# The first norm's factor moved behind the products, in a two-layer kernel on one core

## The chip, the core and the metric

One NeuronCore of a Trainium2 chip runs the whole kernel. TensorE multiplies matrices, VectorE, ScalarE and GpSimd work on elements, and DMA queues (SyncE's, ScalarE's and GpSimd's own) bring data from HBM. The metric is the device time of one launch in microseconds (us).

## The reference, cut to what matters

Two transformer layers over 256 tokens of width 1024, in float32. The change touches the first layer's mixer up to the sum of its two branches.

```python
def rms_norm(x, g):
    y = xf * lax.rsqrt(jnp.mean(xf * xf, axis=-1, keepdims=True) + RMS_EPS)
    return (y * g.astype(jnp.float32)).astype(x.dtype)
...
hn = rms_norm(h, norm_mix_pre[l])
p = hn @ w_in[l]
p_rw, p_ret, g_rw, g_ret = _split(p, IN_SIZES)
# rwkv7_mixer:  p = p + (token_shift(p) - p) * mu
# retention_mixer: q, k, v, g = _split(p, RET_SIZES)
merged = (jax.nn.sigmoid(g_rw) * (y_rw @ w_branch_rw[l])
          + jax.nn.sigmoid(g_ret) * (y_ret @ w_branch_ret[l]))
h = h + rms_norm(merged @ w_out[l], norm_mix_post[l])
```

The factor of a norm, rsqrt(mean of squares), belongs to a token, and the product with `w_in` sums over features, so the factor may be applied before or after the product.

## The kernel before, in words

All weights stream once from HBM in **units** of 1 MB (128 partitions x 2048 numbers). SyncE's queue loads unit u into slot u % 4 of `w_raw` as soon as the unit that held the slot has been used (`load`). A unit is split into two float32r parts: ScalarE writes the high part `w_hi` (`split`, L1410) and VectorE the low part `w_lo`, raw minus high (`split`, L1850). The activations are split in the same way (`x_hi`, `x_lo`), and TensorE sums three products for each tile: high x high, low x high, high x low. ScalarE and VectorE each run their splits two to three units ahead of TensorE, at places that are written into their programs (`ahead`); the order of the instructions on every engine is the order of the code, and semaphores alone tie the engines together.

**The start.** The token rows `x` land in `resid` in two halves of 128 tokens. ScalarE squares them with a sum (`squares`, L1443), VectorE adds (`sum_squares`, L1879), GpSimd raises to -0.5 (`rsqrt`, L486), VectorE multiplies the rows by the factor into `xn` (L1891), TensorE turns `xn` (L767), ScalarE takes the high part out of PSUM with the norm's weights as scale (`turned_hi`, L1509), VectorE the low part (`turned_lo`, L1897). Before and behind the turning TensorE multiplies the identity by itself 5 and 8 times (`keep_busy`, L724). The first unit's high part is written by VectorE (L1908). The first unit's products are L823 (high) and L828 (low); those of later units are L612.

**Units "rw" 0 to 6.** ScalarE copies a unit's result into `psh` (`rw_copy`, L1530 and L1527), and VectorE mixes it with the token before (`shift_mix`, L1988 and L1990) into `pm`. Behind the last of them ScalarE needs three function tables for a sine, a tanh and a sigmoid (L1536, L1568, L1569), and TensorE's next work outside the units, `low_rank` (L844), waits for that sigmoid.

**Units "ret" 0 to 11 and "gates" (counted on as j = 12 to 19).** `WEAVE` lays quarters of these units between the small products of the recurrent mixer and the retention mixer (`fill`). ScalarE evacuates them (`behind`, with `block_copy`, L1541, for j below 12, and a sigmoid, L1561, into `sig_rw` and `sig_ret` for j = 12 to 19). Near the end the mask multiplies the scores (`sco`, L2210) behind the multiply `qd_f` (L2203), TensorE multiplies `sco` with the values (L1091), VectorE normalises into `sg_rm` (L2233, L2237), and TensorE turns that (L1107). Two more units go through the branch of the first mixer and four through that of the second, where VectorE multiplies with `sig_rw` and `sig_ret`.

Of the kernel before, what the change touches and what calls it, by code (L numbers as in the profile page):

```python
# [28 lines left out]
P = 128  # L29
T = 256  # L30
# [24 lines left out]
for _name, _n in STREAM:  # L55
# [8 lines left out]
    "gm_sq": ("rw_init", 1), "gm_v": ("rw_lora", 2), "gm_var": ("rw_css", 2), "gm_wt": ("rw_sums", 2),  # L64
# [101 lines left out]
def two_layers(nc, io, out):  # L166
# [21 lines left out]
    with ctx:  # L188
# [39 lines left out]
        posf = sb("posf", [P, 2, NHALF], F32, m1)  # L228
        posi = sb("posi", [P, NHALF], I32, m1)
# [19 lines left out]
        omka = sb("omka", [P, 4], F32, rb)  # L249
        knorm = norm_s[:, 32:64].rearrange("p (k n) -> p k n", n=16)  # L250
# [158 lines left out]
        def _(sp):  # L409
            for m in range(NHALF):  # L410
                sp.dma_start(resid[:, m, :], x_d[m * P:(m + 1) * P, :]).then_inc(S(f"x_landed{m}"), 16)
            sp.dma_start(ident, kc[:, 0, :]).then_inc(S("ident_landed"), 16)
            sp.dma_start(cols[:, :], io["cols"]).then_inc(S("cols_landed"), 16)
# [57 lines left out]
        def _(pool):  # L471
# [24 lines left out]
            norm(0)  # L496
# [30 lines left out]

            pool.wait_ge(S("rw_done"), 1)
# [5 lines left out]
                               ALU.mult).then_inc(S("ret_kd"), 1)  # L534
            pool.wait_ge(S("ret_done"), 2)
# [72 lines left out]
        def _(pe):  # L608
# [150 lines left out]
            def norm(n):  # L759

                for m in range(NHALF):
                    if m == (n > 0):
                        keep_busy(BUSY[n][0], 4)
                    for k in range(KD):
                        if k % 4 == 0:
                            pe.wait_ge(S("norm_xn"), 4 * n + 2 * m + k // 4 + 1)
                        tr = pe.transpose(pb[k // 2][:, k % 2 * T + m * P:k % 2 * T + (m + 1) * P],  # L767
                                          xn[:, m, k * P:(k + 1) * P], ident)
                        if m and k % 2:
                            tr.then_inc(S("norm_tr"), 1)  # L770
                keep_busy(BUSY[n][1], 4)
# [44 lines left out]
            norm(0)  # L816

            pe.wait_ge(S("first_hi"), 1)
            for c in range(2):
                for k in range(KD):  # L820
                    normed(0)(k)
                    for n, x in enumerate((x_hi, x_lo)):
                        pe.matmul(pb[3 * c][:, c * T:(c + 1) * T], w_hi[:, 0, k * 256 + c * P:k * 256 + (c + 1) * P],  # L823
                                  x[:, k, :], start=(k == 0 and n == 0), stop=False)
            pe.wait_ge(lo_split, 1)
            for c in range(2):
                for k in range(KD):
# [575 lines left out]
        def _(act):  # L1403
# [1258 lines left out]
```

## Time and profile before

| what | value |
|---|---|
| median of 3 runs | 1083.73 us (1083.68 to 1086.38) |
| the profiled execution's own time | 1086.38 us |
| its span, first to last instruction | 1084.6 us |
| mean granted TensorE clock | 0.994 of full speed |
| busy share TensorE / VectorE / ScalarE / GpSimd | 98% / 68% / 47% / 19% |
| read from HBM | 183.31 MB, 170 GB/s over the span |

Busy shares say how long an engine had an instruction in it, not what it waited for. The span leaves out what lies ahead of the first and behind the last instruction; 1.8 us here.

### The profile page before, as it was taken

The numbers are of one execution on the slowest core, as the hardware profiler recorded it, in microseconds if no ns is written. First come the engines' busy times: TensorE is split into PE (matmuls) and PEld (weight loads), VectorE is DVE, ScalarE is ACT, GpSimd is POOL, SyncE is SP. The second block draws the span as 40 slices with busy tenths as digits, with TensorE's granted clock in tenths as the row PEclk, the third lists the DMA queues.
The fourth block names the chain that finished last, engine by engine and source line by source line (L and its number), as shares of the span: only waits on it lengthen the run. The fifth ranks groups of instructions, "written<-read, shape, count | busy, mean of one in ns | idle before, by whom it ended". The sixth has DMA issues, their size and how long they took to land.

```text
span 1084.6 us, 19178 instructions
## 1 busy us (share of the span) xinstructions
PE 1062.0 (98%) x7964; PEld 938.4 (87%) x7964; DVE 738.2 (68%) x905; ACT 512.5 (47%) x601; POOL 205.0 (19%) x161
## 2 busy tenths in 40 slices
PE   7999999999999999999999999999999999999996
PEld 7978888999899999888888888889878888888885
DVE  6869555578678788547767644688866677675465
ACT  5383333553465555346434334645654543443353
POOL 1001262000002211000332400150800123322001
PEclk9999999999999999999999999999999999999998
DMA  8533323446465555545555555744443566555551
GB/s 285 190 117 125 111 83 115 137 159 221 158 212 168 181 193 188 191 165 194 184 179 187 188 193 184 256 136 159 145 153 112 182 221 193 179 181 186 194 192 40
DMA packets 125445, 185.36 MB, mean 171 GB/s; under 512 B 3200, under 2 KB 96944, under 8 KB 125376
## 3 DMA queue, kind: packets, MB, share of 16 engines
q1 hardware_dynamic: 123264, 177.60, 49.0%
q0 software_dynamic: 1968, 6.65, 1.9%
q8 instruction: 52, 0.85, 0.3%
q14 instruction: 17, 0.14, 0.0%
q10 hardware_dynamic: 144, 0.13, 0.0%
HBM read 183.31 MB, written 1.05 MB: 170 GB/s over the span
## 4 chain that ended last, share of the span: by engine, by line
PE 64%; DVE 2%; ACT 2%; issue 0%; POOL 0%; POOLq 0%; DVEq 0%; ACTq 0%
PE bank L639 21%; PE bank L652 20%; PE bank L612 12%; PE bank L704 4%; PE bank L782 2%; PE bank L1378 1%; PE bank L1192 1%; DVE w_lo L1850 1%; PE bank L731 1%; PE bank L1358 1%; PE bank L1336 1%; ACT w_hi L1410 0%; PE bank L1251 0%; PE bank L1232 0%; DVE resid L2569 0%
## 5 line engine op out<-in xcount | busy, mean ns | idle before, releaser
L1850 DVE TENSOR_TENSOR w_lo<-w_raw,w_hi 128x2048 fp32r<-128x2048 f32 x167 | 396.4, 2383 | 187.1 <-ACT w_hi L1410 186.6
L1410 ACT ACTIVATE w_hi<-w_raw 128x2048 fp32r<-128x2048 f32 x166 | 316.3, 1915 | 148.6 <-DMA w_raw<-in_ffn_w_down 87.3
L612 PE MATMUL bank<-x_both,w_hi 128*128 128x256 f32 x1280 | 231.4, 283 | 0.6 <-DVE w_lo L1850 0.4
L639 PE MATMUL bank<-x_both,w_hi 128*128 128x512 f32 x640 | 218.5, 394 | 0.0
L612 PEld LDWEIGHTS bank<-x_both,w_hi 128*128 128x128 f32 x1280 | 196.9, 189 | 2.2 <-DVE w_lo L1850 0.9
L612 PE MATMUL bank<-x_both,w_lo 128*128 128x256 f32 x640 | 180.3, 282 | 0.0
L639 PE MATMUL bank<-x_both,w_lo 128*128 128x256 f32 x640 | 166.1, 280 | 0.0
L639 PEld LDWEIGHTS bank<-x_both,w_hi 128*128 128x128 f32 x640 | 114.8, 188 | 20.5
L652 PE MATMUL bank<-w_hi,x_both 128*128 128x512 f32 x384 | 130.8, 409 | 0.0
L639 PEld LDWEIGHTS bank<-x_both,w_lo 128*128 128x128 f32 x640 | 120.5, 188 | 6.8
L612 PEld LDWEIGHTS bank<-x_both,w_lo 128*128 128x128 f32 x640 | 121.0, 189 | 0.0
L543 POOL CAST h_hi<-hid 128x512 f32 (+1 forms) x33 | 58.5, 1773 | 274.5 <-DVE hid L2359 135.0
L652 PEld LDWEIGHTS bank<-w_hi,x_both 128*128 128x128 f32 x384 | 73.6, 192 | 18.5 <-DVE w_lo L1850 0.5
L652 PE MATMUL bank<-w_hi,h_hi 128*128 128x512 f32 x216 | 84.9, 393 | 0.0
L652 PE MATMUL bank<-w_hi,h_lo 128*128 128x512 f32 x216 | 84.5, 391 | 0.0
L652 PE MATMUL bank<-w_lo,h_hi 128*128 128x512 f32 x216 | 83.8, 388 | 0.0
L652 PE MATMUL bank<-w_lo,x_both 128*128 128x512 f32 x192 | 76.8, 400 | 0.0
L486 POOL TENSOR_TENSOR norm_s<-norm_s 128x1 f32<-128x1 f32 x18 | 10.4, 577 | 276.6 <-DVE norm_s L1879 157.7
L1707 ACT ACTIVATE gate<-gate 128x512 f32<-128x512 f32 x20 | 12.6, 632 | 104.3 <-DVE gate L2353 104.3
L652 PEld LDWEIGHTS bank<-w_hi,h_lo 128*128 128x128 f32 x216 | 40.4, 187 | 9.5
L652 PEld LDWEIGHTS bank<-w_lo,h_hi 128*128 128x128 f32 x216 | 40.5, 188 | 8.9
L652 PEld LDWEIGHTS bank<-w_hi,h_hi 128*128 128x128 f32 x216 | 40.6, 188 | 8.3
(461 smaller groups left out, 1539.1 us busy)
## 6 DMA issues: line engine op xcount, KB each, us to landing
w_raw<-in_w_in SPq DMA_DIRECT2D x45, 1024.0 KB, 5.0
w_raw<-in_ffn_w_up SPq DMA_DIRECT2D x44, 1024.0 KB, 5.1
w_raw<-in_ffn_w_down SPq DMA_DIRECT2D x33, 1024.0 KB, 4.9
w_raw<-in_ffn_w_gate SPq DMA_DIRECT2D x22, 1024.0 KB, 5.1
w_raw<-in_w_out SPq DMA_DIRECT2D x12, 1024.0 KB, 4.9
w_raw<-in_w_branch_ret SPq DMA_DIRECT2D x4, 1024.0 KB, 4.9
w_raw<-in_ple_w_gate SPq DMA_DIRECT2D x4, 1024.0 KB, 4.9
w_raw<-in_w_branch_rw SPq DMA_DIRECT2D x2, 1024.0 KB, 6.1
```

Source lines behind the costliest of these rows:

```text
L543: pool.tensor_copy(h_hi[:, bass.ds(at(2 * j, it, 8), 2), :], hid[:, b, :].rearrange("p (i n) -> p i n", i=2)).then_inc(S(name + "_hhi"), 1)
L612: mm = pe.matmul(dst, w[:, w_slot, c0:c0 + P], x, start=(first and n == 0), stop=(last and n == 2))
L639: mm = pe.matmul(dst, w, x, start=(k == 0 and n == 0), stop=(k == KD - 1 and n == 1))
L652: mm = pe.matmul(pb[banks[m][c]][:, :], x[:, k0 + k, m * P:(m + 1) * P], w[:, u % RING, o:o + 512], start=(k0 + k == 0 and n == 0), stop=( ...
L704: mm = pe.matmul(pb[banks[m][c]][:, :], x[:, k_all, m * P:(m + 1) * P], w[:, (u + i) % RING, o:o + 512], start=False, stop=(i == 1 and k = ...
L731: tr = pe.transpose(pb[first_bank + 2 * m + k // 4][:, k % 4 * P:(k % 4 + 1) * P], xn[:, m, k * P:(k + 1) * P], ident)
L782: return pe.matmul(pb[4 + m][:, i * T:(i + 1) * T], x[:, k, m * P:(m + 1) * P], w[:, (u + i) % RING, k * T:(k + 1) * T], start=start, stop ...
L1192: return pe.matmul(pb[m][:, :], x[:, 4 * i + k, m * P:(m + 1) * P], w[:, (u + i) % RING, k * 512:(k + 1) * 512], start=start, stop=stop)
L1336: mm = pe.matmul(pb[2 + n % 2][:, i * 64:i * 64 + 64], att[n % 2][:, i, :], xd_rm[:, m, h * 64:h * 64 + 64], start=True, stop=True)
L1410: act.activation(w_hi[:, u % RING, :], w_raw[:, u % RING, :], ACT.Copy).then_inc(hi_split, 1)
L1707: act.activation(gate[:, j // 2 % 2, :], gate[:, j // 2 % 2, :], ACT.Silu).then_inc(S(name + "_gate"), 1)
L1850: dve.tensor_tensor(w_lo[:, u % RING, :], w_raw[:, u % RING, :], w_hi[:, u % RING, :], ALU.subtract).then_inc(lo_split, 1)
```

## The change

It does five things. (1) TensorE turns the raw `x` as it lands, without the factor. (2) The factor is applied later: VectorE multiplies it onto the "rw" results (`to_scale`, by `x_scale`, the factor spread over all partitions by two small products into bank 5), ScalarE takes it as the scale of its copies of "ret" units, and the gates are copied out raw, multiplied by GpSimd (`scaled_gates`) and given their sigmoid later by ScalarE (`sigmoids`). (3) Unit 0 is loaded in two halves, the identity and `cols` go out on ScalarE's queue, and unit 0's high and low parts are written in halves by VectorE, the second low half by GpSimd. (4) `rw_copy` becomes `rw_kept` on ScalarE (the value times 1 - mu), so that VectorE's mix needs no subtract. (5) Unit 1's products are written in the order of unit 0's.

```diff
 # SyncE
-            sp.dma_start(ident, kc[:, 0, :]).then_inc(S("ident_landed"), 16)
-            sp.dma_start(cols[:, :], io["cols"]).then_inc(S("cols_landed"), 16)
+            sp.dma_start(first_w[:, 0:4, :], w_in_k[:, 0:4, 0:256]).then_inc(S("first_w"), 16)
+            sp.dma_start(first_w[:, 4:8, :], w_in_k[:, 4:8, 0:256]).then_inc(raw_landed[0], 16)
 # GpSimd
-            norm(0)
+            rsqrt(norm_s[:, 6:7], norm_s[:, 2:3], "norm_ms", 1, "norm_rt")
+            pool.wait_ge(S("first_hi"), 2)
+            pool.tensor_tensor(w_lo[:, 0, UNIT // 2:UNIT], w_raw[:, 0, UNIT // 2:UNIT], w_hi[:, 0, UNIT // 2:UNIT],
+                               ALU.subtract).then_inc(S("norm_xn"), 2)
+            rsqrt(norm_s[:, 7:8], norm_s[:, 3:4], "norm_ms", 2, "norm_rt")
...
+            def scaled_gates(js):
+                for j in js:
+                    pool.wait_ge(S("gates_ev"), j + 1)
+                    dst = (sig_rw if j < 4 else sig_ret)[:, 2 * (j % 4):2 * (j % 4) + 2, :]
+                    pool.tensor_tensor(dst, dst, x_scale[:, :].unsqueeze(1).to_broadcast([P, 2, T]),
+                                       ALU.mult).then_inc(S("gates_raw"), 1)
...
                                ALU.mult).then_inc(S("ret_kd"), 1)
+            scaled_gates(range(8))
             pool.wait_ge(S("ret_done"), 2)
 # TensorE
-            norm(0)
-            pe.wait_ge(S("first_hi"), 1)
+            turn_first()
+            for k in range(KD):
+                if k % 4 == 0:
+                    pe.wait_ge(S("first_hi"), k // 4 + 1)
+                pe.wait_ge(S("norm_hi"), k + 1)
+                for c in range(2):
+                    high_first(0, 4, c, k, x_hi, w_hi, start=(k == 0 and c == 0))
+                normed(0)(k)
+                for c in range(2):
+                    high_first(0, 4, c, k, x_lo, w_hi)
+            pe.wait_ge(S("norm_xn"), 4)
+            for k in range(KD):
+                if k == KD - 1:
+                    pe.wait_ge(S("norm_rt"), 2)
+                    for m in range(NHALF):
+                        pe.matmul(pb[5][:, m * P:(m + 1) * P], norm_s[:, 6 + m:7 + m].to_broadcast([P, P]), ident,
+                                  start=True, stop=True)
+                for c in range(2):
+                    mm = high_first(0, 4, c, k, x_hi, w_lo, stop=(k == KD - 1 and c == 1))
 # ScalarE
-            norm(0)
+            act.dma_start(ident, kc[:, 0, :]).then_inc(S("ident_landed"), 16)
+            act.dma_start(cols[:, :], io["cols"]).then_inc(S("cols_landed"), 16)
+            squares(0, 0, 0)
+            squares(0, 0, 1)
...
-                        dst = sig_rw if j < 16 else sig_ret
-                        act.activation(dst[:, 2 * (j % 4):2 * (j % 4) + 2, :], bank(4 + j % 4, 2),
-                                       ACT.Sigmoid).then_inc(S("gates_ev"), 1)
+                        dst = (sig_rw if j < 16 else sig_ret)[:, 2 * (j % 4):2 * (j % 4) + 2, :]
+                        act.activation(dst, bank(4 + j % 4, 2), ACT.Copy).then_inc(S("gates_ev"), 1)
...
+            for j in range(4):
+                sigmoids(j)
             for b in range(4):
                 act.wait_ge(S("ret_yt"), b + 1)
                 act.activation(yret_hi[:, 2 * b:2 * b + 2, :], bank(b, 2), ACT.Copy).then_inc(S("ret_yhi"), 1)
+            for j in range(4, 8):
+                sigmoids(j)
 # VectorE
+            dve.wait_ge(unit_used, 1)
+            link(dve.tensor_copy(x_scale[:, :], pb[5][:, 0:T]))
+            for j in range(7):
+                to_scale(j)
+                ahead(FIRST["rw"] + j)
+                shift_mix(j)
```

Three places in the order of the instructions. VectorE at the start, before: the factor's sums and multiplies stand ahead of the first unit's high part.

```order
L1954 MEMSET psh 128x4
L1879 SCALAR_TENSOR_TENSOR norm_s<-norm_s 128x1 [waits norm_ss]
L1891 TENSOR_SCALAR xn<-resid,norm_s 128x512 [waits norm_rt]
L1891 TENSOR_SCALAR xn<-resid,norm_s 128x512
L1879 SCALAR_TENSOR_TENSOR norm_s<-norm_s 128x1 [waits norm_ss]
L1891 TENSOR_SCALAR xn<-resid,norm_s 128x512 [waits norm_rt]
L1891 TENSOR_SCALAR xn<-resid,norm_s 128x512
L1908 CAST w_hi<-w_raw 128x2048 [waits raw_landed0]
L1897 SCALAR_TENSOR_TENSOR x_both<-bank,cols,x_both 128x256 [waits norm_hi,cols_landed]
L1897 SCALAR_TENSOR_TENSOR x_both<-bank,cols,x_both 128x256 [waits norm_hi] x7
L1850 TENSOR_TENSOR w_lo<-w_raw,w_hi 128x2048 [waits hi_split,first_hi]
```

VectorE at the start, now (L2003 is the low part of `x`, L2008 the high part of half a unit, its first wait, `ret_qd`, is that for the first half's landing, L2021 the low part of half a unit, L1906 that of a whole one):

```order
L1935 SCALAR_TENSOR_TENSOR norm_s<-norm_s 128x1 [waits norm_ss]
L2003 SCALAR_TENSOR_TENSOR x_both<-bank,cols,x_both 128x256 [waits norm_hi,cols_landed]
L2003 SCALAR_TENSOR_TENSOR x_both<-bank,cols,x_both 128x256 [waits norm_hi]
L2008 CAST w_hi<-w_raw 128x1024 [waits ret_qd]
L2003 SCALAR_TENSOR_TENSOR x_both<-bank,cols,x_both 128x256 [waits norm_hi] x2
L2008 CAST w_hi<-w_raw 128x1024 [waits raw_landed0]
L2003 SCALAR_TENSOR_TENSOR x_both<-bank,cols,x_both 128x256 [waits norm_hi] x4
L2021 TENSOR_TENSOR w_lo<-w_raw,w_hi 128x1024 [waits first_hi]
L1935 SCALAR_TENSOR_TENSOR norm_s<-norm_s 128x1 [waits norm_ss]
L2027 TENSOR_SCALAR keep<-cols 128x14 [waits cols_landed]
L1906 TENSOR_TENSOR w_lo<-w_raw,w_hi 128x2048 [waits hi_split,dve_step]
```

The two multiplies by the factor are gone, and the second half's high part and everything behind it now stand between the low parts of `x`.

VectorE at the last "rw" unit (j = 6), before, where the split of a later unit stands ahead of the wait for that unit's result:

```order
L1850 TENSOR_TENSOR w_lo<-w_raw,w_hi 128x2048 [waits hi_split]
L1988 TENSOR_TENSOR act_w<-psh 128x512 [waits rw_pm,rw_cp]
L1990 SCALAR_TENSOR_TENSOR pm<-act_w,cols,psh 128x256 [waits dve_step]
L1990 SCALAR_TENSOR_TENSOR pm<-act_w,cols,psh 128x256
L2000 TENSOR_SCALAR omka<-cols 128x4 [waits consts_landed]
```

The same place now (L2058 is `to_scale`, L2066 the mix):

```order
L2058 TENSOR_TENSOR psh<-bank,x_scale 128x2x256 [waits rw_pm,unit_used]
L1906 TENSOR_TENSOR w_lo<-w_raw,w_hi 128x2048 [waits hi_split]
L2066 SCALAR_TENSOR_TENSOR pm<-psh,cols,act_w 128x256 [waits rw_cp,rw_init]
L2066 SCALAR_TENSOR_TENSOR pm<-psh,cols,act_w 128x256
L2081 TENSOR_SCALAR omka<-cols 128x4 [waits consts_landed]
```

The split now stands between the multiply that waits for the unit and the mix that the next stage waits for.

GpSimd around the gates, before:

```order
L525 TENSOR_TENSOR kr_rm<-resid 128x8x32 [waits pool_step]
L529 DMA decay<-in_consts 128x1536 [waits pool_step,rw_done]
L530 DMA row_mix<-in_rows 128x1024
L533 TENSOR_TENSOR kr_rm<-kr_rm,small 128x512 [waits ret_tr]
L537 DMA resid<-in_x 128x1024 [waits ret_done]
```

and now:

```order
L547 DMA decay<-in_consts 128x1536 [waits pool_step,rw_done]
L548 DMA row_mix<-in_rows 128x1024
L551 TENSOR_TENSOR kr_rm<-kr_rm,small 128x512 [waits ret_tr]
L543 TENSOR_TENSOR sig_rw<-sig_rw,x_scale 128x512 [waits gates_ev] x4
L543 TENSOR_TENSOR sig_ret<-sig_ret,x_scale 128x512 [waits gates_ev] x4
L556 DMA resid<-in_x 128x1024 [waits ret_done]
```

Eight multiplies over 512 numbers in each partition have come in behind the one that was there.

## Rows read from the trace of the kernel before

**Rows 1.** The page's busy times: us, share of the span, instructions.

```profile
PE 1062.0 (98%) x7964; PEld 938.4 (87%) x7964; DVE 738.2 (68%) x905; ACT 512.5 (47%) x601; POOL 205.0 (19%) x161
```

**Rows 2.** Timeline, the start: start us, duration us, engine, line, operation, count.

```profile
5.89 2.50 PE L724 MATMUL bank<-consts 128*128 128x128 f32 x10 [5.89 <-DMA consts<-in_consts]
8.18 2.35 PE L767 MATMUL bank<-consts,xn 128*128 128x128 f32 x16
...
10.37 1.95 PE L724 MATMUL bank<-consts 128*128 128x128 f32 x16
...
12.41 4.67 PE L823 MATMUL bank<-x_both,w_hi 128*128 128x256 f32 x32
...
19.07 0.51 PE L612 MATMUL bank<-x_both,w_hi 128*128 128x256 f32 x2
...
25.09 0.60 ACT L1527 ACTIVATE psh<-bank 128x512 f32<-128x512 f32 x1
```

**Rows 3.** Timeline, the start, ScalarE and VectorE.

```profile
9.98 3.02 ACT L1509 ACTIVATE x_both<-bank,cols 128x256 fp32r<-128x256 f32 x8 [3.00 <-PE bank L767]
10.14 1.34 DVE L1908 CAST w_hi<-w_raw 128x2048 fp32r<-128x2048 f32 x1 [1.07 <-DMA w_raw<-in_w_in]
...
11.40 3.21 DVE L1897 SCALAR_TENSOR_TENSOR x_both<-bank,cols,x_both 128x256 fp32r<-128x256 f32 x8
...
19.33 1.92 ACT L1410 ACTIVATE w_hi<-w_raw 128x2048 fp32r<-128x2048 f32 x1 [4.23 <-DMA w_raw<-in_w_in]
```

**Rows 4.** Issues of x (two); its DMAs' us to landing; those of cols.

```profile
0.73 0.86 SPq L411 DMA_DIRECT2D resid<-in_x  x2
...
DMA to landing us min/median/max: 3.6/4.0/4.5
...
cols<-in_cols SPq DMA_DIRECT2D x1, 175.0 KB, 5.3
```

**Rows 5.** Timeline and one window (the granted clock is the 1.00 or 0.50) around the last "rw" unit.

```profile
50.39 2.29 DVE L1850 TENSOR_TENSOR w_lo<-w_raw,w_hi 128x2048 fp32r<-128x2048 f32 x1 [0.20 <-ACT w_hi L1410]
...
53.67 0.60 ACT L1527 ACTIVATE psh<-bank 128x512 f32<-128x512 f32 x1 [3.31 <-PE bank L612]
...
58.94 0.42 ACT L1569 ACTIVATE act_w<-pm 128x256 f32<-128x256 f32 x1
...
59.61 1.96 PE L844 MATMUL bank<-act_w,small_w 64*128 64x256 f32 x8 [0.42 <-ACT act_w L1569]
...
64.00:65.00 1.00, 1.00 (x4) 0.80 (x3) 1.00 (x1) 0.99 (x3) 0.00 (x0) 0.50 0.00 0
```

**Rows 6.** Timeline and groups by form, GpSimd and VectorE side by side.

```profile
345.87 1.29 POOL L546 TENSOR_TENSOR h_lo<-hid,h_hi 128x512 f32 x1 [0.16 <-POOL h_hi L543]
...
345.88 3.44 DVE L1850 TENSOR_TENSOR w_lo<-w_raw,w_hi 128x2048 fp32r<-128x2048 f32 x1 [0.96 <-ACT w_hi L1410]
...
L509 POOL TENSOR_TENSOR lm<-pm,lvl 128x1024 f32<-128x1024 f32 x4 | 9.5, 2386 | 33.4 <-PE bank L927 28.6 <-DVE xi L2099 4.8
```

**Rows 7.** Timeline, the scores of the retention mixer.

```profile
207.06 1.28 ACT L1561 ACT_TABLE_LOAD   x1
...
218.89 5.79 DVE L1850 TENSOR_TENSOR w_lo<-w_raw,w_hi 128x2048 fp32r<-128x2048 f32 x2 [1.06 <-ACT w_hi L1410]
...
225.21 1.27 DVE L2210 TENSOR_TENSOR sco<-bank,decay 128x512 f32<-128x512 f32 x2
...
219.27 1.06 POOL L533 TENSOR_TENSOR kr_rm<-kr_rm,small 128x512 f32<-128x512 f32 x1
...
226.63 2.02 PE L1091 MATMUL bank<-vr_rm,sco 128*128 128x128 f32 x16 [0.91 <-DVE sco L2210]
```

**Rows 8.** Timeline, the end of the retention mixer.

```profile
244.98 4.23 DVE L2237 SCALAR_TENSOR_TENSOR sg_rm<-bank,ret_s,sg_rm 128x128 f32<-128x128 f32 x16
...
250.59 2.07 ACT L1650 ACTIVATE yret_hi<-bank 128x512 fp32r<-128x512 f32 x4 [6.37 <-PE bank L1107]
252.51 3.74 ACT L1410 ACTIVATE w_hi<-w_raw 128x2048 fp32r<-128x2048 f32 x2
```

More of the change, by code:

```diff
@@ L830, in _ @@
+            mm.then_inc(unit_used, 1)
+            pe.wait_ge(hi_split, 2)
+            for k in range(KD):
+                for c in range(2):
+                    for n, x in enumerate((x_hi, x_lo)):
+                        high_first(1, 1, c, k, x, w_hi, start=(k == 0 and c == 0 and n == 0))
+            pe.wait_ge(lo_split, 2)
+            for k in range(KD):
+                for c in range(2):
+                    mm = high_first(1, 1, c, k, x_hi, w_lo, stop=(k == KD - 1 and c == 1))
             mm.then_inc(unit_used, 1)
-            for j in range(1, 7):
-                if j >= 3:
-                    pe.wait_ge(S("rw_cp"), max(j - 3, 1))
+            for j in range(2, 7):
+                if j >= 5:
+                    pe.wait_ge(S("rw_cp"), j - 3)
@@ L1950, in norm_halves, with first_lo, first_w @@
                     then()
+            dve.memset(psh_flat[:, :].rearrange("p (g n) -> p g n", g=4)[:, :, 0:1], 0.0)
             link(dve.memset(cmask[:, :, :], 1.0))
             dve.memset(cmask[:, :, :].rearrange("p a (c n) -> p (a c) n", n=CHUNK)[:, :, 0:1], 0.0)
-            dve.memset(psh_flat[:, :].rearrange("p (g n) -> p g n", g=4)[:, :, 0:1], 0.0).then_inc(S("rw_init"), 1)
-            norm(0, "mix_pre", lambda m: None)
-            dve.wait_ge(S("first_hi"), 1)
+            def first_lo(ks):
+                for k in ks:
+                    dve.wait_ge(S("norm_hi"), k // 2 * 2 + 2)
+                    dve.scalar_tensor_tensor(out=x_lo[:, k, :], in0=bank(k // 2, 2)[:, k % 2, :], scalar=col("mix_pre", k),
+                                             in1=x_hi[:, k, :], op0=ALU.mult, op1=ALU.subtract).then_inc(S("norm_lo"), 1)
+            def first_w(half):
+                part = slice(half * UNIT // 2, (half + 1) * UNIT // 2)
+                dve.tensor_copy(w_hi[:, 0, part], w_raw[:, 0, part]).then_inc(S("first_hi"), 1)
+            sum_squares(0, 0)
+            dve.wait_ge(S("cols_landed"), 16)
+            first_lo(range(2))
+            dve.wait_ge(S("first_w"), 16)
+            first_w(0)
+            first_lo(range(2, 4))
+            dve.wait_ge(raw_landed[0], 16)
+            first_w(1)
+            dve.sem_inc(hi_split, 1)
+            first_lo(range(4, 8))
+            dve.wait_ge(S("first_hi"), 1)
+            dve.tensor_tensor(w_lo[:, 0, 0:UNIT // 2], w_raw[:, 0, 0:UNIT // 2], w_hi[:, 0, 0:UNIT // 2],
+                              ALU.subtract).then_inc(S("norm_xn"), 2)
+            dve.sem_inc(lo_split, 1)
+            nxt[0] = 1
+            sum_squares(0, 1)
+            dve.wait_ge(S("cols_landed"), 16)
+            link(dve.tensor_scalar(keep[:, :], col("mu", 0, 14), -1.0, 1.0, ALU.mult, ALU.add))
             ahead(-1)
```

104 lines of the change are left out of this document (51 added, 53 removed).

## The prediction

> **What bounds the kernel now.** I read the page's busy times first [rows 1]: TensorE is busy in 1062.0 of 1084.6 us of the span, so whatever leaves TensorE's order of work unchanged can win only part of the remaining 22.6 us. Then the timeline at the start [rows 2, 3], where a good part of that idle time lies: TensorE does nothing until 5.89, and the first product of unit 0 starts at 12.41. From 19.07, the start of unit 1, it runs without a gap for long; the units 2 to 6 take (53.67 - 25.09) / 5 = 5.72 us each [rows 2, 5], 0.119 us for each of their 48 products. The reader is to see that a microsecond won before 19.07 is won at the end too, if nothing behind it gives it back. So I looked at every later place that the change touches, and took from it who waits for whom: the end of the "rw" units [rows 5], the scores of the retention mixer [rows 7] and its end [rows 8]. At two of them TensorE waits already, 0.42 us and 0.91 us. There the end of a VectorE or ScalarE chain sets TensorE's time, and there the change puts work.
>
> **The start.** Before, the second half of x needs squares, sum, power and multiply before it can be turned. That goes away. What is next: the halves of x land at 0.73 + 3.6 = 4.3 and some 0.4 later + 4.5 = 5.65 [rows 4]. The second 512 KB took 1.3 us, so the 64 KB of the identity and the 175 KB of `cols`, which now go out beside x and no longer behind it, can put the second half off by up to 0.6 us, to 6.2. The identity, which landed at 5.89, now lands between 3.5 (before x's first half, an estimate) and 4.8; I take 3.9. TensorE's five multiplies of the identity are ten records, and until 8.18 these took 0.23 us each where the later sixteen took 0.12 [rows 2]: half clock (1.2 GHz) against full. The turning came from 8.18 on to full speed in its first quarter. So: five multiplies from 3.9 to 6.2, four turnings at 0.22 to 7.1, the other twelve at 0.11. The tenth, which frees ScalarE, is done at about 8.0; before, ScalarE started at 9.98 [rows 3].
>
> From there VectorE is the chain, and it is longer than it was. High parts: 0.38 us each (3.02 / 8), so the first two at 8.85. VectorE's order (shown ahead) gives: two low parts at 0.40 (3.21 / 8) to 9.65; half a cast (1.34 / 2) to 10.35; two low parts to 11.15; the second half of the weights landed when the whole did, at 10.14, so the cast runs to 11.85; four low parts to 13.45. Products of unit 0 start at 10.4 and end 32 x 0.119 = 3.8 us later at 14.2. They then need both halves of the low weights. GpSimd's half is a subtract of 1024 numbers; the nearest row is 2.39 us [rows 6], so 11.9 to 14.3. VectorE's half is 2.29 / 2 = 1.15 us from 13.45, but both engines then have an operation with two operands in SBUF. Where that happens in the trace one waits for the other: VectorE's split beside GpSimd's 1.29 us took 3.44 and not 2.29 [rows 6]. I take VectorE from 14.3 to 15.5. TensorE waits 1.3 us, then 16 products and the two spreading ones (four records at 0.12) end at 17.95. Before, that point was 19.03. **Start: -1.1 us.** Bounds: -2.0 without the collision, -0.4 where the identity lands at 4.8. The DMAs of GpSimd's queue move from ahead of the landing of unit 2 (19.33 [rows 3]) to behind it, so unit 2 isn't late: it costs nothing, and would cost 0.7 if it still landed at 19.3 and TensorE came there 2 us early.
>
> On transfers the Trainium skill speaks against item (3): DMA: Bandwidth & Descriptors, "Issuing engines are not separate DMA queues", says that DMAs of several engines share the same 16 engines and interleave, so that only issue time is saved. By it the tables delay x by their bytes, which is the 0.6 us above; the landing of x's second half in the new trace will show it.
>
> **End of the "rw" units.** The copy (0.60 us on ScalarE) is replaced by `to_scale` (PSUM, 512 numbers, as `sco`'s 0.64 each [rows 7]) on VectorE and two scaled copies on ScalarE (0.7). The mix on VectorE stays behind a split of 2.29 us that was ahead of the wait before [rows 5]; it ends at 57.5, and the tanh that needs it starts at 55.1 + 1.28 + 0.3 + 1.28 = 58.0 behind its table, so this is hidden; without that cover it would cost its own difference, 0.5 us more for each 0.5 that it is late. ScalarE's own chain (copy, three tables of 1.28, sine, tanh, sigmoid) starts after `to_scale` and the scaled copies: 53.67 + 0.7 + 0.75 = 55.1 and not 54.27. The sigmoid ends 0.85 later, and TensorE, which waits for it already, waits 1.27 and not 0.42. **+0.85 us** (0.7 to 1.1). In units 0 to 5 the splits stand behind `to_scale` as well, but come 5.72 - 0.7 - 2.29 = 2.7 us ahead of their use.
>
> **The scores.** ScalarE no longer loads the sigmoid's table at 207.06, so the chain of `yrw` that follows, and with it both splits of 218.89, are 1.28 us earlier. Against it stand GpSimd's multiplies, which begin behind L533 at about 219; five gates are waiting by then. The first split of the two there took 5.79 - 2.29 = 3.5 us [rows 7] because of that one L533 of 1.06 us. Now the second split and `qd_f` (two SBUF operands) each meet a multiply of 1.06 (L533) to 1.29 us (L546); `sco` reads PSUM, and I count nothing for it. VectorE: -1.28 + 2 x 1.15 = +1.0. TensorE waits for exactly this. **+1.0 us**; bounds -0.9 (no collision: the present wait disappears) and +5 (below).
>
> Here the skill's rule is weighed: SBUF — State Buffer, "Who interferes with whom", says that VectorE with two SBUF inputs and GpSimd exclude each other for a whole instruction, and with one SBUF input do not. By it the sum stands; if a PSUM operand did not protect `sco`, two more waits would make it +3.3.
>
> **The end of the retention mixer.** The last gate is copied at about 241 (an estimate: its place less a table load of 1.28) and multiplied by 243.5; VectorE's multiply of `sg_rm` meets it, +1.06 at most. The chain ends at 249.21 [rows 8] and TensorE turns at about 250.0 (ScalarE had the first quarter of it at 250.59), 0.7 us of slack: **+0.4 us** (0 to +0.6). The first four sigmoids (1.28 + 4 x 0.52 = 3.4 us) lie in ScalarE's idle 6.37 us. The other four put off the two splits of 252.51 by 2.1 us; the first is needed at the next unit's start, some 5.7 us behind 254.5, and VectorE's part ends at 258.9: hidden, with 1.3 us left. Elsewhere a scale on a copy costs nothing new (same instruction and size).
>
> **Sum.** -1.1 + 0.85 + 1.0 + 0.4 = +1.15 us. Of the profiled execution (span 1084.6, own time 1086.38, 1.8 around it) that makes a span of 1085.7. Its time was the highest of three, 2.65 above the median, so on the median: 1083.73 + 1.15 = **1084.9 us**. What a measurement here can tell from no change is 0.3%, or 3.25 us.
>
> **The rivals.**
> - *No collisions* (0.20): GpSimd and VectorE pass each other, -2.0 + 0.85 - 0.9 + 0 = -2.05: 1081.7 us. For it: L533 itself was not slowed. Against: both measured meetings cost VectorE over 1.1 us.
> - *Slower, by GpSimd's row of multiplies* (0.12): the five waiting multiplies all go ahead of VectorE's split, 5 x 1.29 = 6.45 instead of 2.3. It decides if GpSimd's next operation wins against a split that has been waiting. Then the wait at L1091 is 5.9 us and the sum +5.2: 1088.9 us. Against: between two operations of GpSimd there is a gap.
> - *The clock falls once more* (0.10): the granted clock goes to half for 3.4 us behind a thin stretch (L844 and what follows it, 0.50 in the window from 64 [rows 5]). TensorE's new 1.3 us gap at the start may do the same: 1.7 us, 1086.6.
> - *The clock's present dip goes* (0.08), since the work before it is moved: -1.7, 1083.2.
> - *As summed* (0.50): 1084.9, by itself 1083.4 to 1086.4.
>
> Slower by over 0.3% (above 1087.0) is the second and a part of the third: 0.15. Faster (below 1080.5) is an edge of the first together with the last: 0.07. Within: 0.78. The range reaches down to the first and up short of the second: 1081.5 to 1087.8.
>
> **What would show it.** L784 (turning) from about 6.2; the first products at about 10.4; a wait of TensorE ahead of its products with the low half near 14, on VectorE's L2021 or GpSimd's L504; unit 1 from about 18.0. L844's counterpart waits about 1.3 us. GpSimd's L543 lies beside a split that takes 3.3 us or more, and the wait for `sco` is about 1.9 us. I am wrong if L2021 starts while L504 runs, if the identity lands late, or if a wait appears at a unit's start.

## The result: 1% slower, and the profile after

The changed kernel takes 1096.63 us (median of 6 runs, 1095.31 to 1097.93), the kernel before beside it 1084.97 us (6 runs, 1083.68 to 1087.38). The ratio is 1.0107, 95% interval 1.0092 to 1.0122: slower, by 11.7 us, where 1.2 us and "within 0.3%" were predicted. The profiled execution took 1096.58 us, its span is 1094.8 us, 10.2 more than the span of before; its mean granted clock 0.989. Executions of one kernel also differ, by how long TensorE's clock is at half in each: of the 23 of the kernel before beside the first experiments, the fastest took 1083.25 us at a mean granted clock of 0.998 and the slowest 1089.21 us at 0.990, so a profile shows one draw.

The page's busy times, which answer to [rows 1]:

```profile
PE 1064.9 (97%) x7968; PEld 941.8 (86%) x7968; DVE 744.3 (68%) x904; ACT 515.7 (47%) x612; POOL 216.7 (20%) x170
```

TensorE is busy 2.9 us longer (a part is half-speed work) and the span is 10.2 longer, so most of the loss is TensorE waiting. What it waits for is in the chain of waits up to 300 us (engine, tile and line, what it waits for: us, times, longest):

```profile
PE bank L631 <- DVE w_lo L1906: 5.6, 1, 5.6
PE bank L743 <- DMA consts<-in_consts: 5.1, 1, 5.1
PE bank L882 <- ACT act_w L1614: 1.4, 1, 1.4
PE bank L723 <- DVE w_lo L1906: 1.3, 1, 1.3
PE bank L792 <- DVE w_lo L2021: 1.0, 1, 1.0
PE bank L631 <- issue: 0.8, 1, 0.8
```

The first of them is ahead of the unit behind the step L1118, near the scores. The last is a gap at 202.5 us for which the profile shows no releaser; the kernel before hasn't got it, and its cause is open.

Timeline, the start, answering to [rows 2, 3]:

```profile
5.06 2.50 PE L743 MATMUL bank<-consts 128*128 128x128 f32 x10 [5.06 <-DMA consts<-in_consts]
7.36 2.97 PE L784 MATMUL bank<-consts,resid 128*128 128x128 f32 x16
9.77 3.03 ACT L1547 ACTIVATE x_both<-bank,cols 128x256 fp32r<-128x256 f32 x8 [3.58 <-PE bank L784]
12.26 4.09 PE L792 MATMUL bank<-x_both,w_hi 128*128 128x256 f32 x32
13.74 2.43 POOL L504 TENSOR_TENSOR w_lo<-w_raw,w_hi 128x1024 fp32r<-128x1024 f32 x1 [6.65 <-DVE w_hi L2008]
15.08 2.17 DVE L2021 TENSOR_TENSOR w_lo<-w_raw,w_hi 128x1024 fp32r<-128x1024 f32 x1
17.30 1.92 PE L792 MATMUL bank<-x_both,w_lo 128*128 128x256 f32 x14 [0.96 <-DVE w_lo L2021]
...
25.67 0.69 DVE L2058 TENSOR_TENSOR psh<-bank,x_scale 128x512 f32<-128x512 f32 x1 [1.59 <-PE bank L792]
```

The identity lands at 5.06, 0.8 us earlier than before, but five multiplies of it (ten records at 0.23 us) still stand ahead of the turning, although the first half of x is there (ScalarE squares it from 4.86). The turning then takes 2.80 us up to the next multiply of the identity (7.36 to 10.16), where it took 2.19 before (8.18 to 10.37): more of its records take about 0.23 us and fewer about 0.12. The windows show a granted clock of 1.00 from 5 to 11 us in both kernels, so that these slow records are half clock is an inference from their length, and not shown. The products start at 12.26, only 0.15 us earlier, and unit 1 ends at 25.67 (before 25.09).

Timeline and one window, the last "rw" unit, answering to [rows 5]; the granted clock is the 0.56:

```profile
54.88 2.28 DVE L1906 TENSOR_TENSOR w_lo<-w_raw,w_hi 128x2048 fp32r<-128x2048 f32 x1
57.08 0.88 DVE L2066 SCALAR_TENSOR_TENSOR pm<-psh,cols,act_w 128x256 f32<-128x256 f32 x2
...
60.58 0.42 ACT L1614 ACTIVATE act_w<-pm 128x256 f32<-128x256 f32 x1
...
61.25 1.96 PE L882 MATMUL bank<-act_w,small_w 64*128 64x256 f32 x8 [1.42 <-ACT act_w L1614]
...
64.00:65.00 1.00, 1.00 (x7) 1.00 (x6) 0.00 (x0) 0.98 (x4) 0.00 (x0) 0.56 0.45 172
```

The half-speed stretch that begins here lasts 6.8 us; before it was 3.4.

Timeline, the scores, answering to [rows 7], and under it one window:

```profile
220.54 13.14 DVE L1906 TENSOR_TENSOR w_lo<-w_raw,w_hi 128x2048 fp32r<-128x2048 f32 x2 [1.06 <-ACT w_hi L1448]
220.90 1.06 POOL L551 TENSOR_TENSOR kr_rm<-kr_rm,small 128x512 f32<-128x512 f32 x1
221.91 4.98 POOL L543 TENSOR_TENSOR sig_rw<-sig_rw,x_scale 128x512 f32<-128x512 f32 x4
226.85 2.47 POOL L543 TENSOR_TENSOR sig_ret<-sig_ret,x_scale 128x512 f32<-128x512 f32 x2
231.63 0.77 PE L631 MATMUL bank<-x_both,w_hi 128*128 128x256 f32 x2 [5.59 <-DVE w_lo L1906]
235.98 1.95 PE L1129 MATMUL bank<-vr_rm,sco 128*128 128x128 f32 x16
...
228.00:229.00 1.00, 0.00 (x0) 0.00 (x0) 1.00 (x1) 0.97 (x1) 1.00 (x2) 0.50 0.63 242
```

and the splits around it as one tile's group (ns of one: least, median, most):

```profile
L1906 DVE TENSOR_TENSOR w_lo<-w_raw,w_hi x4: 2274/2284/10942, 212.4 to 235.4; 128x2048 fp32r<-128x2048 f32 x4
```

One split takes 10.94 us. Its record begins at 220.54, GpSimd's seven operations run back to back at their usual length from 220.90 to 229.32, and the split ends at 231.48, 2.16 us behind the last of them: nearly all of its 2.28 us was still to do when GpSimd's row ended. TensorE waits 5.59 us for it, and during that wait the clock falls to half for 6.8 us (from 228.0). Over half of that stretch lies inside the wait and costs nothing. What costs is the rest: the 24 products that follow take 4.35 us (231.63 to 235.98) where they took 3.1 (222.63 to 225.72), 1.3 us more. The wait of 0.91 us for `sco` is gone, as `sco` is ready by then. From L1118 to L1129 it is 11.0 us where it was 5.2, +5.8, which is 5.6 + 1.3 - 0.9 and a gap of 0.1 less.

The account (the markers are the same step in both profiled executions, "predicted" is the prediction's running sum there):

| place | before | after | lost by there | predicted |
|---|---|---|---|---|
| end of unit 1 | 25.09 | 25.67 | +0.6 | -1.1 |
| first low-rank products (L844, now L882) | 59.61 | 61.25 | +1.6 | -0.25 |
| behind the half-speed stretch (L869, now L907) | 72.5 | 75.7 | +3.2 | -0.25 |
| ahead of the scores (L1080, now L1118) | 221.4 | 224.9 | +3.5 | -0.25 |
| scores times values (L1091, now L1129) | 226.6 | 236.0 | +9.4 | +0.75 |
| turning of the second branch (L1107, now L1145) | 250.0 | 259.3 | +9.3 | +1.15 |
| first unit of the feed-forward (L704, now L723) | 288.1 | 298.6 | +10.5 | +1.15 |
| end | 1084.6 | 1094.8 | +10.2 | +1.15 |

### The profile page after: what moved, and what is told of

Same layout as the page of the kernel before. It is cut to its first block, busy times and chain, and to the rows that moved or that the text cites. A ratio compares the mean times of both kernels' runs of the same rounds, so it can differ in the third digit from the quotient of the medians.

```text
span 1094.8 us, 19215 instructions
## 1 busy us (share of the span) xinstructions
PE 1064.9 (97%) x7968; PEld 941.8 (86%) x7968; DVE 744.3 (68%) x904; ACT 515.7 (47%) x612; POOL 216.7 (20%) x170
## 4 chain that ended last, share of the span: by engine, by line
PE 63%; DVE 2%; ACT 2%; issue 0%; POOL 0%; POOLq 0%; DVEq 0%; ACTq 0%
PE bank L658 20%; PE bank L671 20%; PE bank L631 12%; PE bank L723 4%; PE bank L804 2%; PE bank L1416 1%; PE bank L1230 1%; DVE w_lo L1906 1%; PE bank L750 1%; PE bank L1396 1%; PE bank L1374 0%; ACT w_hi L1448 0%; PE bank L1289 0%; PE bank L1270 0%; DVE resid L2651 0%
## 5 line engine op out<-in xcount | busy, mean ns | idle before, releaser
L1906 DVE TENSOR_TENSOR w_lo<-w_raw,w_hi 128x2048 fp32r<-128x2048 f32 x166 | 401.5, 2427 | 183.9 <-ACT w_hi L1448 183.4
L631 PE MATMUL bank<-x_both,w_hi 128*128 128x256 f32 x1248 | 226.6, 284 | 6.7 <-DVE w_lo L1906 6.0
L631 PEld LDWEIGHTS bank<-x_both,w_hi 128*128 128x128 f32 x1248 | 193.2, 190 | 7.8 <-issue 6.4
L631 PE MATMUL bank<-x_both,w_lo 128*128 128x256 f32 x624 | 176.4, 283 | 0.0
L658 PE MATMUL bank<-x_both,w_lo 128*128 128x256 f32 x640 | 166.1, 280 | 0.0
L658 PEld LDWEIGHTS bank<-x_both,w_hi 128*128 128x128 f32 x640 | 114.8, 188 | 20.7
L631 PEld LDWEIGHTS bank<-x_both,w_lo 128*128 128x128 f32 x624 | 118.7, 190 | 0.0
L492 POOL TENSOR_TENSOR norm_s<-norm_s 128x1 f32<-128x1 f32 x18 | 10.4, 577 | 277.7 <-DVE norm_s L1935 158.4
```

Source lines behind the costliest of these rows:

```text
L631: mm = pe.matmul(dst, w[:, w_slot, c0:c0 + P], x, start=(first and n == 0), stop=(last and n == 2))
L658: mm = pe.matmul(dst, w, x, start=(k == 0 and n == 0), stop=(k == KD - 1 and n == 1))
L1906: dve.tensor_tensor(w_lo[:, u % RING, :], w_raw[:, u % RING, :], w_hi[:, u % RING, :], ALU.subtract).then_inc(lo_split, 1)
```

## The experiments

"Ratio" is against the kernel before on the same chip, whose medians there were 1085.65 to 1086.19 us. "Half" is how long the clock is at half in the one profiled execution, from about 62 and from about 228 us. The intervals are wide beside the smaller steps here: where those of two kernels overlap, the times don't tell them apart, and differences of medians carry 1 to 2 us of that spread.

| kernel | median us (runs) | ratio, 95% interval | half, us |
|---|---|---|---|
| no multiply | 1088.59 (10) | 1.0023, 1.0008 to 1.0038 | 10.2, 0 |
| gaps | 1091.58 (9) | 1.0054, 1.0033 to 1.0075 | 3.4, 0 |
| late | 1088.89 (9) | 1.0031, 1.0021 to 1.0041 | 6.8, 0 |
| no first multiplies | 1092.80 (4) | 1.0070, 1.0049 to 1.0092 | 6.8, 6.8 |
| sine early | 1096.15 (5) | 1.0079, 1.0057 to 1.0100 | 3.4, 6.8 |
| sine early, on before | 1085.01 (11) | 0.9984, 0.9968 to 0.9999 | 0, 0 |
| three repairs | 1084.12 (11) | 0.9978, 0.9966 to 0.9990 | 3.4, 0 |
| + split first | 1085.09 (11) | 0.9996, 0.9982 to 1.0009 | 3.4, 0 |
| + mix first | 1082.60 (10) | 0.9970, 0.9957 to 0.9983 | 3.4, 0 |
| + whole low part | 1085.08 (12) | 0.9989, 0.9977 to 1.0001 | 3.4, 0 |
| + mix first, sigmoids together | 1081.50 (9) | 0.9973, 0.9956 to 0.9990 | 0, 0 |

**No multiply.** GpSimd only signals; the gates lack the factor.

```diff
-                    pool.tensor_tensor(dst, dst, x_scale[:, :].unsqueeze(1).to_broadcast([P, 2, T]),
-                                       ALU.mult).then_inc(S("gates_raw"), 1)
+                    pool.sem_inc(S("gates_raw"), 1)
```

> The changed kernel, in which GpSimd signals the gates without multiplying them (the gates lack the norm's factor, all else is computed). Theory A, GpSimd's row of multiplies keeps VectorE's split out of the SBUF port and so starves TensorE (wait of 5.6 us, and half a clock stretch of 6.8 us behind it): 1096.6 - 6 = about 1090.6 us, no wait of TensorE ahead of the unit behind L1118. Theory B, the wait comes from the moved order of the splits and their DMAs, and the multiplies only happen to lie there: 1096 us or more, wait still there.

1088.59: by the medians the row of multiplies costs 8.0 us of the 11.7 (the account's step is 5.8; the profiled execution here, the slowest of its ten, is 4.9 us shorter than the changed kernel's and has 3.4 us more of half clock at 62). The two splits take 5.80 us again, and TensorE's wait at the scores is gone from the list. Theory B is ruled out.

```profile
222.56 5.80 DVE L1905 TENSOR_TENSOR w_lo<-w_raw,w_hi 128x2048 fp32r<-128x2048 f32 x2 [1.05 <-ACT w_hi L1447]
```

**Gaps.** Each multiply is waited for before the next is sent.

```diff
-                    pool.tensor_tensor(...).then_inc(S("gates_raw"), 1)
+                    link(pool.tensor_tensor(...))
+                    pool.sem_inc(S("gates_raw"), 1)
```

> The changed kernel, with each of GpSimd's gate multiplies followed by a wait on its own semaphore, so that the row has gaps. Theory A1, GpSimd keeps the port only while its instructions follow each other without a gap: the split gets in after one multiply, TensorE waits 1 to 1.5 us, 1091 to 1092.5 us. Theory A2, a waiting VectorE instruction loses against GpSimd as long as GpSimd has anything to do: 1096 us, the same wait of over 5 us.

Timeline, GpSimd and VectorE, and the wait of TensorE there:

```profile
218.87 8.12 DVE L1906 TENSOR_TENSOR w_lo<-w_raw,w_hi 128x2048 fp32r<-128x2048 f32 x2 [1.06 <-ACT w_hi L1448]
...
220.24 1.30 POOL L543 TENSOR_TENSOR sig_rw<-sig_rw,x_scale 128x512 f32<-128x512 f32 x1
221.72 3.12 POOL L543 TENSOR_TENSOR sig_rw<-sig_rw,x_scale 128x512 f32<-128x512 f32 x1 [0.18 <-POOL sig_rw L543]
225.02 3.11 POOL L543 TENSOR_TENSOR sig_rw<-sig_rw,x_scale 128x512 f32<-128x512 f32 x1 [0.18 <-POOL sig_rw L543]
226.91 1.76 DVE L2284 TENSOR_TENSOR qd_f<-resid,decay 128x512 f32<-128x512 f32 x1
228.31 1.50 POOL L543 TENSOR_TENSOR sig_rw<-sig_rw,x_scale 128x512 f32<-128x512 f32 x1 [0.18 <-POOL sig_rw L543]
228.60 1.27 DVE L2291 TENSOR_TENSOR sco<-bank,decay 128x512 f32<-128x512 f32 x2
...
PE bank L1129 <- DVE sco L2291: 2.6, 1, 2.6
```

A gap of 0.18 us is enough: VectorE's split gets in, and the next multiply takes 3.1 us instead of 1.25. (Whether it is the gap itself that lets it in, or that the next multiply isn't sent before the last has ended, this run doesn't tell apart.) By the medians the same eight multiplies now cost 3.0 us and not 8.0. TensorE waits 2.6 us, and for `sco`, not for the split: this is the case that the prediction had summed up, a meeting or two, with a wait of about 1.9 us there. `sco`, with one operand in PSUM, runs beside a multiply at its usual 0.64 us, as I had taken it.

**Late.** The multiplies wait until the last masked score has been written.

```diff
+            pool.wait_ge(S("ret_sc"), 4)
             scaled_gates(range(8))
```

> The changed kernel, with GpSimd's gate multiplies put behind the second mask multiply of the scores (a wait for ret_sc), where VectorE works on PSUM alone for some microseconds. Theory A: as without the multiplies, 1090.6 us, since eight multiplies of 1.25 us fit ahead of the next split. Theory B: about 1096 us.

1088.89, as without multiplies. Timeline: they have moved behind the splits, and nothing on TensorE's path meets them.

```profile
220.55 5.79 DVE L1907 TENSOR_TENSOR w_lo<-w_raw,w_hi 128x2048 fp32r<-128x2048 f32 x2 [1.07 <-ACT w_hi L1449]
...
233.45 5.00 POOL L543 TENSOR_TENSOR sig_rw<-sig_rw,x_scale 128x512 f32<-128x512 f32 x4 [11.47 <-DVE sco L2292]
```

**No first multiplies.** The five multiplies of the identity ahead of the turning are left out (the eight behind it stay).

```diff
-            BUSY = {0: (5, 8), 1: (16, 6), 2: (16, 2), 4: (8, 4)}
+            BUSY = {0: (0, 8), 1: (16, 6), 2: (16, 2), 4: (8, 4)}
```

> The changed kernel, without the five multiplies of the identity ahead of the turning of x. Theory S, the turning is late because TensorE does these five at half clock (2.3 us from 5.06): turning ends at about 8.6 in place of 10.0, unit 1 ends about 1 us earlier, 1095.6 us. Rival S2, the granted clock then rises later by as much, or the weights' landing and VectorE's chain bound the start: no change, 1096.6 us, the turning itself takes 3.4 us.

```profile
4.88 3.68 PE L784 MATMUL bank<-consts,resid 128*128 128x128 f32 x16 [4.88 <-DMA consts<-in_consts]
...
10.69 4.07 PE L792 MATMUL bank<-x_both,w_hi 128*128 128x256 f32 x32
12.68 2.16 DVE L2021 TENSOR_TENSOR w_lo<-w_raw,w_hi 128x1024 fp32r<-128x1024 f32 x1
14.90 1.92 PE L792 MATMUL bank<-x_both,w_lo 128*128 128x256 f32 x14
```

The turning starts 2.48 us earlier, takes longer (3.46 us up to the next multiply, for 2.80), and still ends (8.56) 1.8 us earlier than in the changed kernel. ScalarE's and VectorE's parts of x, the low products and the end of unit 1 are 2.4 earlier. The median fell by 3.8 us, of four runs; the start explains 2.4 of it.

**Sine early.** ScalarE does the sine, with its table load, behind its copies of "rw" unit 5 instead of unit 6; once on the changed kernel, once on the one before.

```diff
+                if j == 5:
+                    act.wait_ge(S("ret_trig"), 2)
+                    act.activation(trig[:, 4:6, :, :], trig[:, 2:4, :, :], ACT.Sin).then_inc(S("ret_sin"), 1)
...
             in_step("rw", rw_kept)
             ahead(FIRST["ret"] - 1)
-            act.wait_ge(S("ret_trig"), 2)
-            act.activation(trig[:, 4:6, :, :], trig[:, 2:4, :, :], ACT.Sin).then_inc(S("ret_sin"), 1)
```

> The changed kernel, in which ScalarE does the sine of the retention's angles (its table load and 0.31 us) behind its copies of the "rw" unit 5 and no longer behind those of unit 6; everything else, GpSimd's row of multiplies too, is as changed. In the changed kernel the sigmoid that TensorE's L882 waits for comes 1.59 us later for that load and sine. Theory A (TensorE's 1.42 us there is ScalarE's chain alone): the tanh then waits for VectorE's mix, which stands behind a split and ends at 57.96, the sigmoid ends at about 60.1, and the wait falls from 1.42 to about 0.5 us; 1096.6 becomes 1095.7. Theory B (the gap of TensorE there is also what keeps the granted clock at half for 6.8 us instead of 3.4): the half-speed stretch behind it shortens to 3.4 us as well, 1.7 us more, 1094.0. Theory C (VectorE's split is the real bound): the wait stays above 1.2 us, 1096.6.

> The kernel before with the same move of the sine to behind the copies of "rw" unit 5. TensorE's wait of 0.42 us ahead of its low-rank products should go: -0.4 us, 1085.4. If the half-speed stretch of 3.4 us behind them hangs on that wait, it goes too: -2.1 us, 1083.7.

On the changed kernel the wait ahead of L882 falls from 1.42 to 0.56 us, and the tanh waits 0.77 us for VectorE's mix behind its split, as theory A said. The median is 0.5 us less, inside its spread; the half-speed stretch at 62 us did get shorter (3.4), but one at 713 us grew by as much. On the kernel before the wait is gone (and the stretch at 64 with it): ratio 0.9984, at the edge of what the runs tell from none.

**Three repairs** (late, no first multiplies, sine early).

> The changed kernel with three repairs at once: GpSimd's gate multiplies wait until the masked scores have been written, the five multiplies of the identity ahead of the turning are left out, and the sine is done behind unit 5. Theory A (the losses are separate and add up): 1096.6 - 7.7 (late multiplies) - 3.8 (no early multiplies of the identity) - 0.9 (sine) = 1084.2 us, that is 0.998 of the kernel before. Theory B (they overlap, because each of the gains is taken back by the next wait or by the clock): not under 1087.

1084.12, and theory B (not under 1087) is ruled out: the losses are separate. That the 1084.2 added up was met to 0.1 us is luck, as each of its terms carries more spread than that, and the 0.9 for the sine was an expectation where 0.5 was measured. The ratio is 0.9978, 0.2% faster. But the sine's move by itself gave the kernel before 0.9984, and leaving out the five multiplies wasn't tried there, so the runs don't show that the change itself, repaired, is worth anything.

```profile
8.62 3.20 PE L744 MATMUL bank<-consts 128*128 128x128 f32 x16
...
11.58 4.08 PE L793 MATMUL bank<-x_both,w_hi 128*128 128x256 f32 x32
```

Here the eight multiplies of the identity behind the turning have come onto TensorE's path in their turn: they end at 11.6, VectorE had the first half of the high weights ready at 10.08, and TensorE no longer waits for the low part. What fewer of them would give wasn't tried.

**Split first**, and **mix first**: the place of VectorE's split at the last "rw" unit.

```diff
 # split first
+                if j == 6:
+                    ahead(FIRST["rw"] + j)
                 to_scale(j)
-                ahead(FIRST["rw"] + j)
+                if j < 6:
+                    ahead(FIRST["rw"] + j)
                 shift_mix(j)
 # mix first
                 to_scale(j)
-                ahead(FIRST["rw"] + j)
+                if j < 6:
+                    ahead(FIRST["rw"] + j)
                 shift_mix(j)
+            ahead(FIRST["rw"] + 6)
```

> As the kernel with three repairs, and at the last "rw" unit VectorE's split stands ahead of the multiply by the factor again, as it did before the change. Theory A: VectorE's mix ends at about 56.8 on the changed kernel's time line and no longer at 57.96, and what is left of TensorE's wait (about 0.5 us) goes: 0.5 us less than the kernel with three repairs, 1083.7. Theory B (the mix was not what the tanh waited for): no difference between the two.

> The kernel with three repairs (late gate multiplies, no early multiplies of the identity, the sine behind unit 5), in which VectorE also does the last "rw" unit's mix ahead of the split and no longer behind it. Theory A (the tanh waited 0.78 us for that mix, and nothing needs the split at once): TensorE's wait of 0.56 us goes, 0.5 us less than the kernel with three repairs, 1083.6. Theory B (the split is late then, 0.9 us later and 2 us more for its wait on ScalarE's copies): a wait at a unit's start takes its place, 1084.1 or more.

Split first didn't take the wait away, by neither theory. Timeline:

```profile
51.43 2.29 DVE L1908 TENSOR_TENSOR w_lo<-w_raw,w_hi 128x2048 fp32r<-128x2048 f32 x1 [1.42 <-ACT w_hi L1449]
53.64 0.68 DVE L2060 TENSOR_TENSOR psh<-bank,x_scale 128x512 f32<-128x512 f32 x1
...
58.99 1.96 PE L883 MATMUL bank<-act_w,small_w 64*128 64x256 f32 x8 [1.37 <-ACT act_w L1616]
```

The early sine had put off ScalarE's high part, the split waited 1.42 us for that, and the multiply by the factor started at 53.64 where it starts at 52.36 with three repairs. With the mix first the wait is gone:

```profile
53.92 0.88 DVE L2068 SCALAR_TENSOR_TENSOR pm<-psh,cols,act_w 128x256 f32<-128x256 f32 x2 [0.98 <-ACT act_w L1571]
54.73 2.28 DVE L1908 TENSOR_TENSOR w_lo<-w_raw,w_hi 128x2048 fp32r<-128x2048 f32 x1
...
57.74 1.99 PE L883 MATMUL bank<-act_w,small_w 64*128 64x256 f32 x8
```

No wait took its place. The times of this kernel and of three repairs can't be told apart (their intervals overlap); the trace can.

**Whole low part.** On three repairs, VectorE alone writes unit 0's low part.

```diff
 # GpSimd
-            pool.tensor_tensor(w_lo[:, 0, UNIT // 2:UNIT], w_raw[:, 0, UNIT // 2:UNIT], w_hi[:, 0, UNIT // 2:UNIT],
-                               ALU.subtract).then_inc(S("norm_xn"), 2)
 # VectorE
-            dve.wait_ge(S("first_hi"), 1)
-            dve.tensor_tensor(w_lo[:, 0, 0:UNIT // 2], w_raw[:, 0, 0:UNIT // 2], w_hi[:, 0, 0:UNIT // 2],
-                              ALU.subtract).then_inc(S("norm_xn"), 2)
+            dve.wait_ge(S("first_hi"), 2)
+            dve.tensor_tensor(w_lo[:, 0, :], w_raw[:, 0, :], w_hi[:, 0, :],
+                              ALU.subtract).then_inc(S("norm_xn"), 4)
```

> The kernel with three repairs, in which VectorE writes unit 0's whole low part at once at the start and GpSimd writes none of it. Theory A (at the start the two engines take turns, so that GpSimd's share buys nothing): VectorE's whole part takes 2.29 us in place of 2.16 us for the half that met GpSimd's, the low products start 0.1 us later at most, and the time is the same as with three repairs, 1084.1 to 1084.2. Theory B (they work side by side, and the 2.16 us are of another cause): a whole part takes 3.3 us or more, and the time is 1.0 us longer, 1085.1.

```profile
12.97 2.28 DVE L2021 TENSOR_TENSOR w_lo<-w_raw,w_hi 128x2048 fp32r<-128x2048 f32 x1
...
15.44 2.29 DVE L1906 TENSOR_TENSOR w_lo<-w_raw,w_hi 128x2048 fp32r<-128x2048 f32 x1
15.46 2.68 POOL L492 TENSOR_TENSOR norm_s<-norm_s 128x1 f32<-128x1 f32 x1 [8.30 <-DVE norm_s L1935]
...
18.20 0.71 PE L853 MATMUL bank<-consts,norm_s 128*128 128x128 f32 x4 [0.96 <-POOL norm_s L492]
```

VectorE's part was as theory A said: the whole takes 2.28 us alone, the half beside GpSimd 2.16. The median is 1085.08, 1.0 us above that of three repairs, but the two intervals overlap, so the time decides nothing. The trace shows a new loss: here GpSimd's power of one number per partition (0.55 us in the changed kernel) began 0.02 us behind VectorE's next split and took 2.68 us, and TensorE's spreading products waited for it. So the exclusion works in both directions: here GpSimd paid.

**Sigmoids together.** On mix first, ScalarE gives the last four gates their sigmoid with the first four.

```diff
-            for j in range(4):
+            for j in range(8):
                 sigmoids(j)
...
-            for j in range(4, 8):
-                sigmoids(j)
```

> The kernel with three repairs and the mix ahead of the split, in which ScalarE gives all eight gates their sigmoid before it copies the turned y of the second branch, and none behind it. There ScalarE has 3.23 us idle behind the first four, and four more take 2.2. Theory A (the last four, 2.2 us ahead of the splits of the next units, are what makes the low part of a unit late at 285 us, where TensorE waits 1.30 us and in the kernel before 0.39 us): the splits come 2.2 us earlier and that wait falls to 0.4 us; 1082.6 becomes 1081.7. Theory B (the splits there wait for a transfer, whatever ScalarE did before; ScalarE's split shows 1.07 us of waiting for the weights): the wait stays at 1.3 us and the time at 1082.6.

```profile
282.42 1.92 ACT L1449 ACTIVATE w_hi<-w_raw 128x2048 fp32r<-128x2048 f32 x1 [1.69 <-DMA w_raw<-in_ffn_w_up]
283.60 0.47 PE L724 MATMUL bank<-w_hi,x_both 128*128 128x512 f32 x1 [0.61 <-DVE w_lo L1906]
```

TensorE's wait falls from 1.30 to 0.61 us, most of what theory A gave; what is left is the transfer of theory B. This kernel has the lowest median, 1081.50, 0.27% below the kernel before; by the ratios (0.9973 and 0.9970) it isn't ahead of mix first.

## Why the prediction was wrong

**The scores, +1.0: the failed step.** The meetings were priced one by one, "2 x 1.15", by the one meeting in the trace, and the case that happened, GpSimd's row of multiplies ahead of VectorE's split, had a chance of 0.12 because "between two operations of GpSimd there is a gap". There was none: six multiplies and the operation ahead of them run without one. The step measured +5.8. The rival gave 5.9 us of waiting and 5.59 came, but the agreement is partly luck: the rival had five multiplies in the row and TensorE waiting for `sco` at L1091; six ran, and TensorE waited one step earlier, for the split itself (L631), and not at all for `sco`. What the rival lacked too is the 1.3 us of half-speed work behind the wait. By the medians, removing the row gave 8.0 us, gaps gave 5.0, moving it gave 7.7. The term of -1.28 for the table that ScalarE no longer loads was right in direction: the splits began 1.9 us earlier on TensorE's time line (4.4 us ahead of L1118, where it was 2.5 ahead of L1080), and the row took it all back.

On the exclusion itself the rows agree with the Trainium skill, SBUF — State Buffer, "Who interferes with whom", that a VectorE instruction with two SBUF inputs contends with a GpSimd instruction that reads SBUF, and that the ports they share are an exclusive lock (2.68 us for 0.55, 2.17 for an estimated 1.15). My mistake was to take it that a waiting split loses one instruction.

**The start, -1.1: missed, +0.6.** Two terms were wrong. The identity was estimated to land at 3.9, ahead of x; it landed at 5.06, 1.2 us later. And the turning was priced as before, slow only in its first quarter; it took 2.80 us for 2.2, 0.6 more. The five multiplies of the identity, a filler before, stood on the chain, and the removal experiment gave 2.4 us at the end of unit 1. The collision of L504 with L2021 was right (2.17 us; 1.15 + 1.0), as was the wait it makes (0.96; 1.3 predicted). The sign given for it wasn't: L2021's record starts at 15.08 while L504's runs to 16.17, and only its length, and its end 1.08 us behind L504's, show that it waited. Of the other two signs of being wrong, both came: the identity landed late, and TensorE waited at the start of a unit, twice (L631, L723).

**End of the "rw" units, +0.85: right for the wait, +1.00.** That the mix behind the split is hidden held only with the sine's table in front of the tanh: with the sine gone it cost 0.56 us. The clock was the miss: the stretch there doubled. Of this I can show only that it goes with the waits loosely: a wait of 1.4 us ahead of it came with 10.2, 6.8 and 3.4 us in different kernels; without a wait it was gone in two and 3.4 us in a third (mix first). Each of these is one execution. What sets its length stays open.

**The end of the mixer, +0.4: small and covered.** The last multiply met `sg_rm` (3.12 us for 2.29), with -0.1 at the turning:

```profile
251.58 1.30 POOL L543 TENSOR_TENSOR sig_ret<-sig_ret,x_scale 128x512 f32<-128x512 f32 x1 [7.52 <-ACT sig_ret L1607]
...
251.91 3.12 DVE L2314 TENSOR_TENSOR sg_rm<-sg_rm,ret_s 128x2048 f32<-128x2048 f32 x1
```

"Hidden, with 1.3 us left" for the last four sigmoids was wrong: TensorE's wait at the first feed-forward unit is 0.94 us longer (1.33 for 0.39), of which 0.7 came back when they were moved.

Together: the span was to grow by 1.15 us and grew by 10.2. Of the 9 us between, the scores are 4.9, the start 1.7, the clock behind the "rw" units 1.6, the place of the first feed-forward unit 1.2; the rest is under 0.5 each way.

On item (3) the tables did delay x: its second half took 5.3 us to land where it took 4.5, so it landed 0.8 us later (0.6 predicted). That is in line with the Trainium skill, DMA: Bandwidth & Descriptors, "Issuing engines are not separate DMA queues"; it cost nothing here, since the identity's multiplies ran on to 7.36 and it landed at about 6.5.

## What to carry to other kernels

Before giving an idle GpSimd a row of elementwise work, look for what VectorE does with two SBUF operands at that time and who waits for it: price the whole row, not one meeting, and put the row behind the operation that TensorE waits for, or gaps into it. When data starts to land earlier, take out the filler that used to cover its absence, and look again at the filler behind. A long wait of TensorE can cost more than itself: here the clock fell in it, and the work behind it took 1.3 us more.

## What the runs showed of the hardware

- A VectorE split of 2.29 us took 10.94 beside seven GpSimd operations of 8.4 us in all without gaps; with gaps of 0.18 us between the multiplies the two engines alternated.
- Which wins the first meeting doesn't follow from the records' starts alone: GpSimd's L551 began 0.36 us behind the split and wasn't slowed, its L492 began 0.02 us behind one and was. What decides stays open.
- The clock fell during a 5.59 us wait of TensorE and stayed at half for 6.8 us, 3.2 of them behind the wait; with a wait of 2.6 us a few microseconds further on (for `sco`, in the kernel with gaps) it didn't fall; one execution of each.
